# Causal convolution of 31 taps: two channel blocks on VectorE and two on ScalarE with GpSimd, in place of three and one

## The chip, the cores and the metric

The kernel runs on one core of a Trainium2 chip. The metric is the time of one execution on the device, in microseconds; times before are the median of three runs, and the profile is of one more execution.

## The reference, cut to what matters

Two transformer layers are computed in float32 for 512 tokens of width 1024. The change lies in the first part of the first layer: a hybrid of a sparse attention (here DSA) and a gated depthwise convolution, whose outputs are put side by side and go through `w_out`.

```python
h = rmsnorm(x, norm_mix_g)
q, k, v, qi, ki, wi, glu = split(h @ w_in)
a_out = dsa_attention(rope(q), rope(k), v, rope(qi), rope(ki), wi)   # 8 heads, 4 query blocks
ga, gg = jnp.split(glu, 2, axis=-1)          # 512 channels each
u = ga * sigmoid(gg)
u = causal_dwconv(u, conv_b_w, conv_b_b)     # 31 taps, each channel by itself
b_out = silu(layernorm(u, ln_b_g, ln_b_b))   # mean and variance over the 512 channels
x = x + jnp.concatenate([a_out, b_out], axis=-1) @ w_out
```

Then come a cross attention to `mem`, a feed-forward layer, and the whole second layer, none of which the change touches.

## The kernel before, in words

Each engine has its own hand-written program (`block.sync`, `block.gpsimd`, `block.scalar`, `block.vector`, `block.tensor`), and they meet at semaphores only. The order of the work on an engine is the order of its program.

**Weights.** Every large product is made of float32 parts. A chunk of weights (128x1024) is loaded by the sync engine into one of two buffers `weights_raw`. ScalarE casts it to `weights_high` (`high`, L574; it waits for the load, and for TensorE to be done with the chunk two before). GpSimd subtracts to get `weights_low` (`low`, L520; it waits for ScalarE's cast). TensorE waits for `weight_low` of a chunk and runs its matmuls (L1478, or L1637 for the value chunks). So each chunk goes load, ScalarE, GpSimd, TensorE, with two buffers.

**The stage of the change.** After the sixteen chunks of `w_in`, all engines run a common numbering of 37 steps (`DSA_STEPS`). A step holds, on TensorE: the logits of a head and query block (L1660), the transposes of the probabilities of the head two steps back (L1667), in steps 0 to 15 one chunk of the weights for the keys (8 chunks "kc", 24 matmuls each) and values (8 chunks "vc", 12 matmuls each) of the cross attention, and probability times value of the head three steps back (L1683). VectorE scales and masks the logits (L1116), ScalarE takes the exponential (L708) and copies the transposed probabilities to SBUF (L717).

**The convolution.** It is laid into these steps as filler. The 512 channels are four blocks of 128 partitions, and a tap is one multiply-add over 128x512. Blocks 0, 1 and 2 are VectorE's: 93 taps, four to a step (`CONV`, `taps_before`, L1083 to L1091), each one instruction that reads `glu` and a weight column and adds to a PSUM bank `aux[5]`; the last of a block writes `conv`. Block 3 is done by two engines: ScalarE multiplies `glu` by the weight into one of two buffers `product` (`conv_product`, L686 to L694; the buffers share memory with a tensor `rel`, so the profile names them `rel`), and GpSimd adds it to `conv[:, 3]` in place (`conv_tap`, L531 to L535). The add of tap k waits for product k and for the add before; product k waits for add k-2, whose buffer it takes. `products_before` says which products belong to a step: one in each of the steps 0 to 15, then 14 in steps 16 to 23. GpSimd's own order is written out: the sixteen `low` of steps 0 to 15, one add after each, then the last fifteen adds in a row (L549 to L553).

**What waits for the convolution.** In step 26 (`LN_MEAN`) TensorE waits for all taps of all blocks (L1696, L1697) and sums `conv` over the channels (L1699); the layer norm, its SiLU and the start of the product with `w_out` follow in steps 26 to 36. Everything behind that wait in TensorE's program waits too. Before the taps, VectorE multiplies each block of `glu` with its gate: block 3 first (L1102, which releases ScalarE's first product), then block 0, and blocks 1 and 2 when their taps begin (L1097).

## Time and profile before

| | us |
|---|---|
| median of 3 runs | 1474.32 (1473.62 to 1474.35) |
| the profiled execution | 1474.19 |
| its span from first to last instruction | 1472.5 |
| TensorE busy in the span | 1392.9 (95%) |
| VectorE busy | 843.7 (57%) |
| GpSimd busy | 580.7 (39%) |
| ScalarE busy | 554.3 (38%) |

The profiled execution takes 1.7 us more than its span, and 0.13 us less than the median. Over the whole span TensorE is busy almost all the time, but a busy share is a mean over stages with different limits; the stage of the change lies between 143 and 300 us. Times below are microseconds from the start of the span. An instruction's length and the distance between two starts are different things: on GpSimd the next start can come a little before the end of the last instruction, or a little after.

### The profile page before, as it was taken

What the parts mean: (1) busy time and instruction counts of PE and PEld (TensorE: products, weight loads), DVE (VectorE), ACT (ScalarE), POOL (GpSimd) and SP (SyncE); (2) the same over time, 40 slices, a digit from 0 to 9 for tenths busy, and PEclk for the clock granted to TensorE, in tenths of its full rate; (3) what the DMA queues carried; (4) which work ended last, traced back from release to release, by engine and by line L of the source; (5) the groups of instructions that cost most, each with busy time, mean ns of one, the idle gap of its engine ahead of it and who ended that gap; (6) DMA issues with size and microseconds to landing.
All of it is one profiled execution on the core that took longest, in us unless ns stands there. A gap on an engine that the chain in (4) does not pass through costs nothing.

```text
span 1472.5 us, 18113 instructions
## 1 busy us (share of the span) xinstructions
PE 1392.9 (95%) x6180; PEld 1109.5 (75%) x6180; DVE 843.7 (57%) x1135; ACT 554.3 (38%) x862; POOL 580.7 (39%) x262
## 2 busy tenths in 40 slices
PE   6799989999989999999999988998899999999997
PEld 5477855778768888888888865665788888888885
DVE  3898885264356777777642468887663433333232
ACT  6424664533334323223232234545442233223221
POOL 3146983033223444444444332221144444444341
PEclk9899995699999999999999999999899999999998
DMA  4122320022113222223322221111022232223221
GB/s 169 44 79 93 129 101 1 0 78 79 58 43 100 85 100 100 94 91 105 104 95 95 86 86 57 37 44 46 27 92 96 89 100 100 96 92 115 98 86 70
DMA packets 31294, 120.07 MB, mean 82 GB/s; under 512 B 3472, under 2 KB 3600, under 8 KB 31248
## 3 DMA queue, kind: packets, MB, share of 16 engines
q1 hardware_dynamic: 30816, 118.50, 23.8%
q10 hardware_dynamic: 432, 0.96, 0.2%
q8 instruction: 29, 0.48, 0.1%
q14 instruction: 17, 0.14, 0.0%
HBM read 117.35 MB, written 2.10 MB: 81 GB/s over the span
## 4 chain that ended last, share of the span: by engine, by line
issue 47%; PE 38%; POOL 10%; DVE 3%; ACT 1%; DMA 1%; POOLq 0%; SPq 0%; DVEq 0%; ACTq 0%
PE acc L1478 33%; POOL weights_low L520 10%; PE acc L1637 1%; PE aux L1660 1%; DVE aux L1090 1%; DMA x_tok<-x 1%; PE aux L1611 0%; PE aux L1683 0%; PE aux L1667 0%; PE aux L1565 0%; PE aux L1892 0%; POOLq L525 0%; ACT weights_high L574 0%; DVE kv L1029 0%; DVE masked L1116 0%
## 5 line engine op out<-in xcount | busy, mean ns | idle before, releaser
L520 POOL TENSOR_TENSOR weights_low<-weights_raw,weights_high 128x1024 fp32r<-128x1024 f32 (+1 forms) x204 | 528.1, 2589 | 854.8 <-ACT weights_high L574 846.2
L574 ACT CAST weights_high<-weights_raw 128x1024 fp32r<-128x1024 f32 (+1 forms) x202 | 222.2, 1100 | 574.2 <-PE acc L1478 560.4
L1478 PE MATMUL acc<-a_high,weights_high 128*128 128x512 f32 x1056 | 424.3, 402 | 3.6 <-DVE a_low L995 1.5
L1478 PE MATMUL acc<-a_high,weights_low 128*128 128x512 f32 x1056 | 413.7, 392 | 0.0
L1478 PE MATMUL acc<-a_low,weights_high 128*128 128x512 f32 x1056 | 413.5, 392 | 0.0
L1478 PEld LDWEIGHTS acc<-a_high,weights_high 128*128 128x128 f32 x1056 | 200.2, 190 | 52.0 <-issue 5.5
L1478 PEld LDWEIGHTS acc<-a_low,weights_high 128*128 128x128 f32 x1056 | 199.8, 189 | 42.3 <-issue 3.1
L1478 PEld LDWEIGHTS acc<-a_high,weights_low 128*128 128x128 f32 x1056 | 199.4, 189 | 42.2
L1478 PE MATMUL acc<-h_high,weights_high 128*128 128x512 f32 x352 | 137.8, 392 | 0.0
L1478 PE MATMUL acc<-h_high,weights_low 128*128 128x512 f32 x352 | 137.2, 390 | 0.0
L1478 PE MATMUL acc<-h_low,weights_high 128*128 128x512 f32 x352 | 137.2, 390 | 0.0
L1185 DVE TENSOR_TENSOR square_sum<-square_sum,square 128x512 f32<-128x512 f32 x44 | 106.0, 2408 | 41.4 <-ACT square L755 21.0
L1175 DVE TENSOR_TENSOR residual<-acc,residual 128x512 f32 (+1 forms) x40 | 27.6, 690 | 159.2 <-PE acc L1478 158.8
L1264 DVE TENSOR_TENSOR h_low<-work,h_high 128x512 f32 x44 | 88.6, 2014 | 39.7 <-ACT h_high L816 39.7
L1258 DVE TENSOR_TENSOR work<-acc,row_factor 128x512 f32<-128x512 f32 x44 | 30.4, 692 | 105.5 <-PE acc L1478 105.5
L1478 PEld LDWEIGHTS acc<-h_high,weights_low 128*128 128x128 f32 x352 | 66.1, 188 | 13.8
L1478 PEld LDWEIGHTS acc<-h_high,weights_high 128*128 128x128 f32 x352 | 66.1, 188 | 13.5
L1478 PEld LDWEIGHTS acc<-h_low,weights_high 128*128 128x128 f32 x352 | 66.2, 188 | 13.3
L1090 DVE SCALAR_TENSOR_TENSOR aux<-glu,par,aux 128x512 f32<-128x512 f32 x87 | 65.7, 755 | 2.3
L813 ACT ACTIVATE work<-work 128x512 f32<-128x512 f32 x44 | 27.8, 631 | 97.5 <-DVE work L1255 93.9
L1253 DVE SCALAR_TENSOR_TENSOR work<-gated,par,work 128x512 f32<-128x512 f32 x22 | 55.4, 2520 | 3.3 <-DVE work L1251 3.3
L534 POOL TENSOR_TENSOR conv<-conv,rel 128x512 f32<-128x512 f32 x30 | 39.2, 1307 | 11.2 <-ACT rel L693 10.2
(319 smaller groups left out, 1801.3 us busy)
## 6 DMA issues: line engine op xcount, KB each, us to landing
weights_raw<-w SPq DMA_DIRECT2D x172, 512.0 KB, 3.2
weights_raw<-w SPq DMA_DIRECT2D x32, 704.0 KB, 4.0
x_tok<-x SPq DMA_DIRECT2D x4, 512.0 KB, 7.7
out<-y_tok SPq DMA_DIRECT2D x4, 512.0 KB, 3.7
x_tok<-mem SPq DMA_DIRECT2D x2, 512.0 KB, 10.2
lru_weights<-blockdiag ACTq DMA_DIRECT2D x1, 512.0 KB, 3.3
sine<-positions ACTq DMA_DIRECT2D x1, 256.0 KB, 6.8
par<-params ACTq DMA_DIRECT2D x1, 164.5 KB, 4.8
```

The source lines that it names most:

```text
L520: g.tensor_tensor(weights_low[:, s, 0:cols], weights_raw[:, s, 0:cols], weights_high[:, s, 0:cols].bitcast(F32), ALU.subtract).then_inc(we ...
L534: g.tensor_tensor(conv[:, 3], conv[:, 3], product[:, k % 2], ALU.add).then_inc(last_conv_steps, 1)
L574: a.copy(weights_high[:, s, 0:cols], weights_raw[:, s, 0:cols]).then_inc(weight_high, 1)
L813: a.activation(work[:, 0], work[:, 0], ACT.Silu).then_inc(silu_ready, 1)
L1090: ins = v.scalar_tensor_tensor(dst, src, weight, aux[5][:], ALU.mult, ALU.add)
L1175: v.tensor_tensor(residual[:, bass.ds(n, 1)].rearrange("p a n -> p (a n)"), acc[:, s], residual[:, bass.ds(n, 1)].rearrange("p a n -> p (a ...
L1185: v.tensor_tensor(total_, total_, squares, ALU.add).then_inc(summed, 1)
L1253: own.then(v.scalar_tensor_tensor(work[:, 0], gated[:, 1:1 + T], dcol("fconv_w", c + 1), work[:, 0], ALU.mult, ALU.add))
L1258: v.tensor_tensor(work[:, 1], acc[:, 1], row_factor[:], ALU.mult).then_inc(tile_out[1], 1)
L1264: v.tensor_tensor(at(dst_low, i), work[:, 1], at(dst_high, i).bitcast(F32), ALU.subtract).then_inc(operand_low, 1)
L1478: last = t_.matmul(acc[:, bank, 0:cols], w[:, s, wide], x_[:, k0 + k, 0:cols], start=start and k == opens and n == 0, stop=stop and k == c ...
L1637: last = t_.matmul(acc[:, b], x_[:, 2 * part + k, rows], w[:, s, wide], start=part == 0 and k == 0 and p_ == 0, stop=part == 3 and k == 1 ...
```

## The change

Block 2 goes from VectorE to ScalarE with GpSimd. `CONV` has blocks 0 and 1 (62 taps), three to a step. A new list `PRODUCTS` has block 3, then block 2 (62 products). The first product of each block writes `conv` with the bias and needs no add, so GpSimd makes 60 adds. The waits count adds by `adds_before`, and still hold a product until the add two before it is done. The products are spread evenly over steps 0 to 24, and GpSimd's adds follow the same table, with two or three behind each `low`. VectorE multiplies blocks 3 and 2 of `glu` with their gates first. TensorE's wait in step 26 is for the 60 adds.

```diff
-        CONV = [(n, k) for n in range(3) for k in range(TAPS)]
+        CONV = [(n, k) for n in range(2) for k in range(TAPS)]
+        PRODUCTS = [(n, k) for n in (3, 2) for k in range(TAPS)]
...
         def taps_before(step):
 
-            return min(4 * min(step, CONV_STEPS) if step < CONV_STEPS else len(CONV), len(CONV))
+            return min(3 * min(step, CONV_STEPS) if step < CONV_STEPS else len(CONV), len(CONV))
+
+        def adds_before(i):
+
+            return sum(k > 0 for _, k in PRODUCTS[:i])
...
         def products_before(step):
 
-            return min(step + 1 if step <= 2 * KB else
-                       2 * KB + 1 + (step - 2 * KB) * (TAPS - 2 * KB - 1) // (CONV_STEPS - 2 * KB), TAPS)
+            return min(1 + step * len(PRODUCTS) // (CONV_STEPS + 1), len(PRODUCTS))
...
-            def conv_tap(k):
-
-                pool.wait_ge(products, k + 1)
-                if k > 1:
-                    pool.wait_ge(last_conv_steps, k - 1)
-                g.tensor_tensor(conv[:, 3], conv[:, 3], product[:, k % 2], ALU.add
+            def conv_tap(i):
+
+                n, k = PRODUCTS[i]
+                if k == 0:
+                    return
+                pool.wait_ge(products, i + 1)
+                if i > 1:
+                    pool.wait_ge(last_conv_steps, adds_before(i))
+                g.tensor_tensor(conv[:, n], conv[:, n], product[:, i % 2], ALU.add
                                 ).then_inc(last_conv_steps, 1)
...
             for c in range(CHUNK["kc"] + 2, CHUNK["out"] + 2):
                 low(c // 2, c % 2, KB * P)
-                conv_tap(c - CHUNK["kc"] - 1)
-            for k in range(CHUNK["out"] - CHUNK["kc"] + 1, TAPS):
-                conv_tap(k)
+                step = c - CHUNK["kc"] - 2
+                for i in range(products_before(step), products_before(step + 1)):
+                    conv_tap(i)
+            for i in range(products_before(CHUNK["out"] - CHUNK["kc"]), len(PRODUCTS)):
+                conv_tap(i)
...
-            def conv_product(k):
-
-                src, weight = glu[:, 3, k:k + T], col("conv_w", 3 * TAPS + k)
+            def conv_product(i):
+
+                n, k = PRODUCTS[i]
+                src, weight = glu[:, n, k:k + T], col("conv_w", n * TAPS + k)
                 if k == 0:
-                    act.wait_ge(glu_ready, 1)
-                    ins = a.activation(conv[:, 3], src, ACT.Identity, scale=weight, bias=col("conv_b", 3))
+                    act.wait_ge(glu_ready, 4 - n)
+                    ins = a.activation(conv[:, n], src, ACT.Identity, scale=weight, bias=col("conv_b", n))
                 else:
-                    if k >= 3:
-                        act.wait_ge(last_conv_steps, k - 2)
-                    ins = a.activation(product[:, k % 2], src, ACT.Copy, scale=weight)
+                    if i >= 2:
+                        act.wait_ge(last_conv_steps, adds_before(i - 1))
+                    ins = a.activation(product[:, i % 2], src, ACT.Copy, scale=weight)
...
-            v.tensor_tensor(glu[:, 3, TAPS - 1:TAPS - 1 + T], glu[:, 3, TAPS - 1:TAPS - 1 + T], gate[:, 3],
-                            ALU.mult).then_inc(glu_ready, 1)
+            for n in (3, 2):
+                v.tensor_tensor(glu[:, n, TAPS - 1:TAPS - 1 + T], glu[:, n, TAPS - 1:TAPS - 1 + T], gate[:, n],
+                                ALU.mult).then_inc(glu_ready, 1)
...
-                    pe.wait_ge(last_conv_steps, TAPS - 1)
+                    pe.wait_ge(last_conv_steps, adds_before(len(PRODUCTS)))
```

The order on GpSimd, steps 13 to 15 and the adds after them, before (L520 is `low`, L534 the add):

```order
L534 TENSOR_TENSOR conv<-conv,rel 128x512
L520 TENSOR_TENSOR weights_low<-weights_raw,weights_high 128x1024
L534 TENSOR_TENSOR conv<-conv,rel 128x512
L520 TENSOR_TENSOR weights_low<-weights_raw,weights_high 128x1024
L534 TENSOR_TENSOR conv<-conv,rel 128x512 x15
```

And now, for steps 12 to 15 and after (L524 is `low`, L541 the add):

```order
L541 TENSOR_TENSOR conv<-conv,rel 128x512 x2
L524 TENSOR_TENSOR weights_low<-weights_raw,weights_high 128x1024
L541 TENSOR_TENSOR conv<-conv,rel 128x512 x2
L524 TENSOR_TENSOR weights_low<-weights_raw,weights_high 128x1024
L541 TENSOR_TENSOR conv<-conv,rel 128x512 x3
L524 TENSOR_TENSOR weights_low<-weights_raw,weights_high 128x1024
L541 TENSOR_TENSOR conv<-conv,rel 128x512 x24
```

Behind the first fifteen `low` stand 36 adds in place of 15, and behind the sixteenth 24 in place of 15. The sixteen `low` keep their places among themselves.

The order on ScalarE in one step of the key chunks, before (`rel` is the product, L574 the cast of a chunk):

```order
L708 ACTIVATE prob,small<-masked,small 128x128
L717 COPY probT<-aux 128x128
L574 CAST weights_high<-weights_raw 128x1024
L674 COPY kcT<-acc 128x256
L693 ACTIVATE rel<-glu,par 128x512
```

And now, a step with three products:

```order
L718 ACTIVATE prob,small<-masked,small 128x128
L727 COPY probT<-aux 128x128
L583 CAST weights_high<-weights_raw 128x1024
L683 COPY kcT<-acc 128x256
L703 ACTIVATE rel<-glu,par 128x512 x3
```

The step's cast stands before its products, so the products of a step stand before the next step's exponential and cast.

## Rows read from the trace of the kernel before

**Rows 1.** Busy time by engine in five stretches of core 0 (first row: the columns).
```profile
core 0: us, PE busy (x) PEld busy (x) DVE busy (x) ACT busy (x) POOL busy (x), PEclk, DMA share, GB/s
155.00:174.50 19.50, 19.39 (x148) 17.93 (x148) 17.10 (x31) 13.44 (x32) 18.23 (x10) 1.00 0.38 132
174.50:205.40 30.90, 28.69 (x136) 22.19 (x136) 24.93 (x46) 18.40 (x39) 25.86 (x15) 1.00 0.36 121
205.40:241.00 35.60, 29.87 (x105) 19.08 (x104) 31.28 (x55) 21.53 (x48) 24.15 (x17) 0.65 0.13 43
241.00:251.30 10.30, 10.30 (x34) 6.87 (x33) 2.10 (x6) 3.61 (x9) 1.27 (x1) 0.50 0.00 1
251.30:300.00 48.70, 47.38 (x197) 35.25 (x198) 14.80 (x30) 23.25 (x39) 0.00 (x0) 0.70 0.00 0
```

**Rows 2.** Timeline of VectorE: start, length, operation, [idle before it].
```profile
213.64 0.55 DVE L1116 CUSTOM_DVE_ANT_0 masked<-aux,score 128x384 f32<-128x384 f32 x1
...
217.15 0.55 DVE L1116 CUSTOM_DVE_ANT_0 masked<-aux,score 128x384 f32<-128x384 f32 x1
```

**Rows 3.** Timeline of TensorE around the mean of the layer norm.
```profile
243.20 2.07 PE L1660 MATMUL aux<-kT,qT 64*128 64x512 f32 x2
...
247.20 2.07 PE L1660 MATMUL aux<-kT,qT 64*128 64x512 f32 x2
...
250.12 1.38 PE L1683 MATMUL aux<-v_tok,probT 128*128 128x64 f32 x6
251.29 4.69 PE L1699 MATMUL acc<-conv,ones 128*128 128x512 f32 x8
```

**Rows 4.** Timeline of GpSimd, beginning, middle and end of the taps.
```profile
147.27 2.37 POOL L520 TENSOR_TENSOR weights_low<-weights_raw,weights_high 128x1024 fp32r<-128x1024 f32 x1 [5.13 <-ACT weights_high L574]
149.58 1.29 POOL L534 TENSOR_TENSOR conv<-conv,rel 128x512 f32<-128x512 f32 x1
150.81 2.39 POOL L520 TENSOR_TENSOR weights_low<-weights_raw,weights_high 128x1024 fp32r<-128x1024 f32 x1
...
173.20 1.74 POOL L534 TENSOR_TENSOR conv<-conv,rel 128x512 f32<-128x512 f32 x1
174.89 2.41 POOL L520 TENSOR_TENSOR weights_low<-weights_raw,weights_high 128x1024 fp32r<-128x1024 f32 x1
177.25 1.27 POOL L534 TENSOR_TENSOR conv<-conv,rel 128x512 f32<-128x512 f32 x1
...
219.51 2.67 POOL L534 TENSOR_TENSOR conv<-conv,rel 128x512 f32<-128x512 f32 x2 [0.93 <-ACT rel L693]
...
239.66 2.67 POOL L534 TENSOR_TENSOR conv<-conv,rel 128x512 f32<-128x512 f32 x2 [0.89 <-ACT rel L693]
```

**Rows 5.** Groups by line, 143 to 243 us: count, busy, mean ns, idle before.
```profile
L1090 DVE SCALAR_TENSOR_TENSOR aux<-glu,par,aux 128x512 f32<-128x512 f32 x87 | 65.7, 755 | 2.3
L534 POOL TENSOR_TENSOR conv<-conv,rel 128x512 f32<-128x512 f32 x30 | 39.2, 1307 | 11.2 <-ACT rel L693 10.2
```

**Rows 6.** Timeline of ScalarE, one step of the middle.
```profile
186.59 0.72 ACT L693 ACTIVATE rel<-glu,par 128x512 f32<-128x512 f32 x1
187.21 0.49 ACT L708 ACTIVATE prob<-masked,small 128x256 f32<-128x256 f32 x1
...
187.70 0.35 ACT L717 COPY probT<-aux 128x256 f32<-128x256 f32 x1
189.54 1.05 ACT L574 CAST weights_high<-weights_raw 128x1024 fp32r<-128x1024 f32 x1 [1.49 <-PE acc L1637]
```

**Rows 7.** Timeline of VectorE: two products of the gated unit (glu).
```profile
142.91 0.69 DVE L1102 TENSOR_TENSOR glu<-glu,gate 128x512 f32<-128x512 f32 x1 [6.65 <-ACT gate L658]
...
172.70 1.10 DVE L1097 TENSOR_TENSOR glu<-glu,gate 128x512 f32<-128x512 f32 x1
```

**Rows 8.** Chain that ended last, 147 to 300 us: start, length, what.
```profile
149.78 5.13 PE acc L1478 x24
...
155.59 2.88 PE acc L1478 x24
159.30 2.88 PE acc L1478 x24
...
174.85 3.00 PE acc L1637 x12
186.70 2.75 PE acc L1637 x12
...
241.14 59.91 issue
```

## The prediction

> **What bounds the kernel now.** I read the busy table by stretches first [rows 1]. From 155 to 174.5 us (steps with key chunks) TensorE is busy 19.39 of 19.5 us: it sets the pace. GpSimd, at 18.23, has just as little room. In the value chunks, to 205.4 us, TensorE still has 28.69 of 30.9. From 205.4 to 241 us, where no chunks are left, VectorE is the fullest engine (31.28 of 35.6), TensorE has idle time (29.87), and GpSimd is busy for 24.15. VectorE's timeline shows the pace there: two masks start 3.51 us apart, with nothing idle ahead of either [rows 2], and four taps of 0.755 us each [rows 5] fill most of that. So VectorE's load costs something, but only in the last third.
>
> Then the place where it all meets. GpSimd's last pair of adds starts at 239.66 and takes 2.67 [rows 4], so block 3 is done at 242.33. TensorE's sum for the mean starts at 251.29, straight behind its own work of the steps before (a step every 4.00 us, then probability times value from 250.12) [rows 3]. The adds are thus 8.96 us early, and that is all the slack that they have. The chain that ended last agrees: up to 241.14 its pieces are in this stage, and what follows is one piece of 59.91 us in which nothing is waited for that the profile shows [rows 8]. After the mean GpSimd does nothing until 300 us, and VectorE only 14.80 of 48.7 us [rows 1]: no work can be given back there.
>
> **The change part by part.**
>
> *VectorE loses 31 taps*: 31 x 0.755 = 23.4 us of busy time. Three taps and a mask of 384 columns make about 0.55 + 3 x 0.77 = 2.9 us a step where there were 3.5. VectorE stops being the pace of any step. That gain counts only if nothing else holds the mean. Its upper bound is TensorE's idle time in the two stretches, (30.9 - 28.69) + (35.6 - 29.87) = 7.9 us [rows 1].
>
> *ScalarE gains 31 products*: 31 x 0.72 = 22.3 us, and is busy for 18.40 of 30.9 and 21.53 of 35.6 us now [rows 1, 6]. Busy time is there. The order matters more: a product waits for the add two before it, and the next step's exponential and cast stand behind it. In a step with three products the third waits for the step's first add. From there ScalarE needs 0.62 to the exponential, 0.49 to the copy, 0.35 for it, 1.05 for the cast [rows 6], together 2.51 and about 0.15 of handing over; GpSimd meanwhile does two adds, 2 x 1.40 = 2.80 (below). The cast is ready 0.15 us before GpSimd needs it. I cost it at nothing, covered by those two adds; if they were shorter, it would show.
>
> *GpSimd gains 30 adds, and this is the term that decides.* Its work is one row now, without a hole to hide in, so I add it up from starts, not lengths [rows 4]. The first `low` starts at 147.27 as before: ahead of it only two products of `glu` instead of one stand on VectorE (0.69 us more [rows 7]), while ScalarE is still on its way to the first exponential; cost 0 to 0.7, I take 0. Then:
> - 16 `low`, each 2.36 to the next start (174.89 to 177.25): 37.8 us.
> - 15 adds with a `low` behind them, 1.23 each (149.58 to 150.81): 18.5 us.
> - 44 adds with another add behind them. That add waits for the one before to end. A pair takes 2.67 and one alone 1.27, so the distance is 1.40 us: 61.6 us. It is 2.67 both at 219.51, while VectorE runs its taps, and at 239.66, when VectorE has none left: a quieter VectorE doesn't make adds shorter.
> - the last add: 1.27 us.
> - one collision: the add at 173.20 took 1.74 instead of 1.27 beside VectorE's product of `glu` at 172.70, which itself took 1.10 instead of 0.69 [rows 7]. Two such products fell among the adds before, one does now: 0.5 us.
>
> That is 119.7 us, and the last add ends at 147.27 + 119.7 = 267.0.
>
> For the price of an add there is a second source. The Trainium skill, GPSIMD Engine Reference, section "Elementwise — side-by-side cycle accounting", gives 4497 ns for an add of 2048 float32 elements a partition; an estimate by proportion is 1.12 us for 512, and with 60 adds at that distance the sum would end at 252.3. The rows have the same operation at the same size, 1.27 long and 1.40 apart in a row, so the sum goes by them.
>
> *The chunks are slowed, at no cost.* A step takes GpSimd 2.36 + 1.23 + 1.4 x 1.40 = 5.6 us, where TensorE's is 3.71 now for a key chunk (155.59 to 159.30) and 3.95 for a value chunk (174.85 to 186.70, three steps) [rows 8]. TensorE will stand idle about a third of steps 1 to 15, for `weights_low`. That is not added: the mean waits for GpSimd's last add anyway.
>
> *To the mean.* The last product may start when the third-last add ends, 2 x 1.40 = 2.8 us before the last one does. From its start: 0.62 to the exponential of step 25, 0.49 to the copy, 0.35 for it [rows 6], then probability times value, 1.17 to the mean [rows 3], with some 0.4 of handing over: 3.0 us, so the mean starts about 0.2 behind the last add, at 267.2. Before: 251.29. Difference 15.9 us.
>
> *Small waits.* GpSimd may stand now and then where the product comes late (steps with the copies of `vc` or of the attention's output). Lower bound 0; upper bound the wait that its adds have now, 10.2 us [rows 5]. I take 1.1, near the lower end, since that wait arose in steps that VectorE held up.
>
> *After the mean* (48.7 us) nothing is moved; TensorE is at 0.70 of its full clock on average there [rows 1], and where its changes fall may shift by a us or two.
>
> Sum: 15.9 + 1.1 = 17.0 us. 1474.19 + 17.0 = 1491.2, and against the median, which is 0.13 higher, 1491.3.
>
> **The rivals.**
>
> *Product and add in lockstep.* ScalarE reaches its products late in every step of the tail, because the exponential waits for a mask; GpSimd has only two products ahead of it. For it: the adds wait for products for 10.2 us today [rows 5], over the last 15 adds. With 22 adds there it would be 10.2 x 22/15 = 15 us: 1506. Against it: those masks were late by VectorE's four taps, and 2.9 us a step is now less than the 2.4 x 1.40 = 3.4 that the adds need. It decides once VectorE's step is over 3.4 us.
>
> *TensorE's clock.* Standing idle, TensorE falls to the lower of its levels (0.50 granted from 241 to 251.3 us [rows 1], that is 1.2 GHz of 2.4). After a pause a key chunk took 5.13 us from 149.78 on, instead of 2.88 [rows 8]. If it stayed there, steps would take 2.25 us more for the chunk and some 0.4 for the small products, 6.4 us with a key and 6.6 with a value chunk, against GpSimd's 5.6. With six and eight of them that is 5 + 8 = 13 us, an upper bound, since two buffers of weights let one engine run ahead: 1504. Against it: that slow chunk had no gap in it, and the next took 2.88 again; and a TensorE slower than GpSimd has no gaps. It decides where TensorE's step is over 5.6 us.
>
> *The relief pays: faster.* VectorE is the pace from 205.4 to 241 us, and is relieved; if the adds fit into GpSimd's time, the mean moves forward by TensorE's idle 7.9 us: 1466.4. The point from which this decides is the adds' price: the mean at 243.4 leaves 243.4 - 147.3 - 37.8 = 58.3 us for 60 adds, 0.97 each. The nearest row is VectorE's own 0.69 for such an operation [rows 7]; none of GpSimd's is under 1.27. The Trainium skill, Perfetto Trace Analysis, section "Optimizing Scalar/DVE Operations", says that with VectorE saturated it may make sense to move work to ScalarE or even GpSimd; by that rule the change is right, and this is the case in which the time follows it.
>
> *No change.* Were an add 1.1 us from the next (VectorE's product beside GpSimd took 1.10 [rows 7]), the end would be at 147.3 + 37.8 + 66 = 251.1, and the mean where it was: 1474 to 1476. This is also where the estimate from the GPSIMD Engine Reference leads: 252.3, some 1.5 us later than before.
>
> **How the numbers follow.** A measurement of this kernel can tell about 0.2%, 2.9 us, from no change. Chances: the sum 0.80, lockstep 0.08, clock 0.06, relief 0.03, no change 0.03. The first three are slower, so slower 0.94, same 0.03, faster 0.03. If the adds in a row lost their gap (1.27 for 1.40, 44 x 0.13 = 5.7 us), the sum would be 1485.6; I go down to 1486.5, and up to 1500, which holds most of the 10.2 us of late products and a us or two of the clock. The full rivals at 1504 and 1506 lie outside.
>
> **What would show it.** In the new profile: 60 adds back to back, with few us of idle before them; distances of 1.40 in a row; the last ending near 267, and the mean right behind it, near 268. VectorE's waits for TensorE's logits should grow, TensorE should wait for `weights_low` in steps 1 to 15, about 1.9 us in each, and GpSimd be busy near 38 + 78 us between 147 and 267. The stretch from the mean to 300 should keep its 48.7 us. The forecast is wrong if adds wait for products by more than some 3 us in total, if an add is under 1.2 us, if a step of TensorE with a chunk is longer than GpSimd's, or if the mean is not the first thing that waits for the last add.

## The result, and the profile after

| | before | after |
|---|---|---|
| median of 4 runs, us | 1474.34 (1473.62 to 1474.55) | 1498.38 (1496.30 to 1501.49) |
| ratio | | 1.016 (1.0143 to 1.0177) |
| the profiled execution, its span | 1474.19, 1472.5 | 1497.59, 1495.9 |
| last add of block 3, or 2, ends | 242.33 | 271.03 |
| the mean starts on TensorE | 251.29 | 275.57 |
| from there to the end of the span | 1221.2 | 1220.3 |

The change makes the kernel 1.6% slower. The profiled executions are 23.4 us apart, and the mean of the layer norm is 24.3 us later: all of the loss lies ahead of it. Forecast were 1491.3 and 17.0 us.

The page of the kernel after, busy time by engine:

```profile
PE 1403.3 (94%) x6180; PEld 1114.0 (74%) x6180; DVE 821.4 (55%) x1104; ACT 575.0 (38%) x893; POOL 617.0 (41%) x292
```

Against before, VectorE has lost 22.3 us, ScalarE has gained 20.7 and GpSimd 36.3. The work has moved as meant; no engine is fuller than TensorE, and the time is worse. The stretches tell more (TensorE, weight load, VectorE, ScalarE, GpSimd, clock):

```profile
155.00:174.50 19.50, 16.31 (x115) 15.30 (x114) 9.88 (x20) 11.52 (x25) 18.64 (x13) 0.91 0.35 109
174.50:205.40 30.90, 24.10 (x105) 19.24 (x105) 14.80 (x28) 18.01 (x37) 28.53 (x19) 0.83 0.26 86
205.40:241.00 35.60, 25.43 (x104) 17.83 (x102) 17.05 (x34) 22.04 (x43) 31.61 (x21) 0.83 0.28 89
240.00:271.00 31.00, 28.69 (x88) 18.41 (x87) 12.05 (x27) 23.32 (x48) 27.89 (x22) 0.50 0.01 3
251.30:277.00 25.70, 25.29 (x74) 16.15 (x75) 6.16 (x17) 16.86 (x35) 17.75 (x14) 0.50 0.00 1
```

In the first three, TensorE has lost 3.1, 4.6 and 4.4 us of busy time against [rows 1], and GpSimd is the fullest engine in each. In the last two the picture turns: TensorE has little idle time again (2.3 of 31.0 us, 0.4 of 25.7), at half the clock.

The whole way of TensorE from 147 us to its step 16, the first without a chunk, is longer by 21.6 us. Before, and after:

```profile
147.00:208.88 61.88, 56.78 (x325) 48.14 (x325) 52.29 (x95) 37.51 (x86) 54.52 (x30) 0.94 0.36 120
```
```profile
147.00:230.44 83.44, 64.83 (x325) 54.10 (x326) 40.80 (x80) 50.15 (x103) 76.54 (x48) 0.84 0.28 89
```

Idle time makes 13.5 us of it: 18.6 after, 5.1 before. The other 8.1 us are the same 325 matmuls at a lower granted clock, 0.84 on average for 0.94. Of the idle time, 10.1 us are five waits for `weights_low` (before: one, of 3.1), and 7.5 us are waits for ScalarE's copies (`probT` 3.3, `kcT` 3.0, `vc` 1.2).

GpSimd's timeline of the kernel after (L524 is `low`, L541 the add; in brackets idle time before it):

```profile
147.11 2.36 POOL L524 TENSOR_TENSOR weights_low<-weights_raw,weights_high 128x1024 fp32r<-128x1024 f32 x1 [5.13 <-ACT weights_high L583]
149.43 2.71 POOL L541 TENSOR_TENSOR conv<-conv,rel 128x512 f32<-128x512 f32 x2
...
192.71 2.42 POOL L524 TENSOR_TENSOR weights_low<-weights_raw,weights_high 128x1024 fp32r<-128x1024 f32 x1 [1.36 <-ACT weights_high L583]
...
217.40 2.37 POOL L524 TENSOR_TENSOR weights_low<-weights_raw,weights_high 128x1024 fp32r<-128x1024 f32 x1 [1.58 <-ACT weights_high L583]
...
221.86 1.27 POOL L541 TENSOR_TENSOR conv<-conv,rel 128x512 f32<-128x512 f32 x1 [0.84 <-ACT rel L703]
223.55 2.41 POOL L524 TENSOR_TENSOR weights_low<-weights_raw,weights_high 128x1024 fp32r<-128x1024 f32 x1 [0.43 <-ACT weights_high L583]
...
237.29 33.74 POOL L541 TENSOR_TENSOR conv<-conv,rel 128x512 f32<-128x512 f32 x24
```

This is the row that the prediction added up. It ends at 237.29 + 33.74 = 271.03 and is 123.92 us long. The four waits in brackets behind its start come to 1.36 + 1.58 + 0.84 + 0.43 = 4.21; without them it is 119.71, and 119.7 was forecast. The last 24 adds are (33.74 - 1.27) / 23 = 1.41 us apart.

TensorE around the mean, after (compare [rows 3]):

```profile
263.48 2.07 PE L1671 MATMUL aux<-kT,qT 64*128 64x512 f32 x2
...
267.48 2.07 PE L1671 MATMUL aux<-kT,qT 64*128 64x512 f32 x2
...
271.49 2.07 PE L1671 MATMUL aux<-kT,qT 64*128 64x512 f32 x2
...
274.40 1.38 PE L1694 MATMUL aux<-v_tok,probT 128*128 128x64 f32 x6
275.57 5.00 PE L1710 MATMUL acc<-conv,ones 128*128 128x512 f32 x6
```

The steps follow each other at 4.00 us with no idle time, as in [rows 3], and the mean stands behind them, 4.54 us after the last add. So it does not wait for the adds, as it does not before; TensorE itself has become late. The logits of its step 16, before and after:

```profile
208.88 0.91 PE L1660 MATMUL aux<-kT,qT 64*128 64x384 f32 x2
```

```profile
230.44 0.91 PE L1671 MATMUL aux<-kT,qT 64*128 64x384 f32 x2
```

From there to the mean it is 42.4 us before and 45.1 now.

**Where the four waits begin.** ScalarE of the kernel after, from the last key chunk to the first value chunk:

```profile
183.58 0.72 ACT L703 ACTIVATE rel<-glu,par 128x512 f32<-128x512 f32 x1 [2.85 <-POOL conv L541]
184.21 0.39 ACT L718 ACTIVATE prob<-masked,small 128x128 f32<-128x128 f32 x1
...
184.74 1.04 ACT L583 CAST weights_high<-weights_raw 128x1024 fp32r<-128x1024 f32 x1
185.68 0.37 ACT L683 COPY kcT<-acc 128x256 f32<-128x256 f32 x1
...
191.59 1.04 ACT L583 CAST weights_high<-weights_raw 128x1024 fp32r<-128x1024 f32 x1 [3.67 <-PE acc L1648]
```

and TensorE beside it:

```profile
182.79 0.33 PE L1678 MATMUL aux<-ident,prob 128*128 128x128 f32 x1
186.15 0.76 PE L1648 MATMUL acc<-weights_high,m_high 128*128 128x512 f32 x1 [3.03 <-issue]
186.71 0.63 PE L1648 MATMUL acc<-weights_high,m_low 128*128 128x512 f32 x1
...
192.62 0.40 PE L1648 MATMUL acc<-weights_high,m_low 128*128 128x512 f32 x1
```

The step's third product takes the buffer of its first, so it waits 2.85 us for GpSimd's add, and all of ScalarE's program waits behind it: the exponential, the cast, and the copy of `kcT`, which ends at 186.05. TensorE's first value chunk starts 0.10 behind that end; it needs both halves of `acc`. (The profile gives "issue" here; that the copy is what it waited for is read from the two times and from the program. The profile of e3, below, names the copy at the same place: `PE acc L1648 <- ACT kcT L683: 4.4, 1, 4.4`.) TensorE stood still for 3.03 us, and after that the same matmul takes 0.63 us instead of 0.40; the granted clock of 185 to 190 us is 0.50, which is 1.2 GHz of 2.4. The chunk takes 5.2 us where it took 2.75 [rows 8], so the cast of 191.59 waits 3.67 us for it, and GpSimd's `low` at 192.71 waits 1.36. At 210 us it goes the same way with the copies of `vc`: 1.21 us on TensorE, 2.86 on ScalarE, 1.58 on GpSimd. Two key chunks, from 166.04 and 177.46 us, have matmuls at the lower clock too (0.41 us instead of 0.28), each behind a wait of 2.3 to 2.5 us for `weights_low`.

Waits of the kernel after, 143 to 276 us (total, times, longest):

```profile
DVE masked L1127 <- PE aux L1671: 55.8, 21, 6.8
ACT rel L703 <- POOL conv L541: 34.2, 30, 2.8
...
PE aux L1694 <- ACT probT L727: 5.9, 3, 2.1
...
POOL conv L541 <- ACT rel L703: 0.8, 1, 0.8
```

ScalarE waits for GpSimd 34.2 us, and the adds wait for products once, 0.8 us: of the pair, GpSimd is the slow one. In steps 16 to 19 TensorE waits 5.9 us for `probT`, which stands on ScalarE behind products that wait for adds.

### The profile page after: what moved, and what is told of

Read it like the earlier page. It is cut to its first block, busy times and chain, and to the rows that moved or that the text cites. A ratio compares the mean times of both kernels' runs of the same rounds, so it can differ in the third digit from the quotient of the medians.

```text
span 1495.9 us, 18173 instructions
## 1 busy us (share of the span) xinstructions
PE 1403.3 (94%) x6180; PEld 1114.0 (74%) x6180; DVE 821.4 (55%) x1104; ACT 575.0 (38%) x893; POOL 617.0 (41%) x292
## 4 chain that ended last, share of the span: by engine, by line
issue 47%; PE 33%; POOL 16%; DVE 2%; ACT 1%; DMA 1%; POOLq 0%; SPq 0%; DVEq 0%; ACTq 0%
PE acc L1489 31%; POOL weights_low L524 10%; POOL conv L541 5%; DMA x_tok<-x 1%; PE aux L1622 0%; PE aux L1576 0%; POOLq L529 0%; PE aux L1903 0%; ACT weights_high L583 0%; DVE kv L1039 0%; DVE kv L1047 0%; PE aux L1605 0%; ACT a_high L600 0%; DVE turned L1040 0%; DVE y_tok L1460 0%
## 5 line engine op out<-in xcount | busy, mean ns | idle before, releaser
L524 POOL TENSOR_TENSOR weights_low<-weights_raw,weights_high 128x1024 fp32r<-128x1024 f32 (+1 forms) x204 | 527.2, 2584 | 847.2 <-ACT weights_high L583 838.7
L541 POOL TENSOR_TENSOR conv<-conv,rel 128x512 f32<-128x512 f32 x60 | 76.8, 1280 | 7.0 <-ACT rel L703 0.8
L1489 PEld LDWEIGHTS acc<-h_low,weights_high 128*128 128x128 f32 x352 | 66.1, 188 | 13.5
L703 ACT ACTIVATE rel<-glu,par 128x512 f32<-128x512 f32 x60 | 42.5, 722 | 34.4 <-POOL conv L541 34.2
```

Source lines behind the costliest of these rows:

```text
L524: g.tensor_tensor(weights_low[:, s, 0:cols], weights_raw[:, s, 0:cols], weights_high[:, s, 0:cols].bitcast(F32), ALU.subtract).then_inc(we ...
L541: g.tensor_tensor(conv[:, n], conv[:, n], product[:, i % 2], ALU.add).then_inc(last_conv_steps, 1)
L703: ins = a.activation(product[:, i % 2], src, ACT.Copy, scale=weight)
L1489: last = t_.matmul(acc[:, bank, 0:cols], w[:, s, wide], x_[:, k0 + k, 0:cols], start=start and k == opens and n == 0, stop=stop and k == c ...
```

## The experiments

In the profiled executions the part of the span behind the mean varies by up to 10 us, so the table gives it beside the mean. The first four columns are of one profiled execution. The runs were made on several chips, on which the kernel before had medians from 1474.34 to 1476.38 us, so kernels are compared by the ratio, which is against the kernel before on the same chip.

| | step 16 starts | last add ends | mean starts | span behind it | median | ratio (95%) |
|---|---|---|---|---|---|---|
| before | 208.88 | 242.33 | 251.29 | 1221.2 | 1474.34 | 1 |
| after | 230.44 | 271.03 | 275.57 | 1220.3 | 1498.38 | 1.016 (1.0143 to 1.0177) |
| e1 narrow adds | 232.06 | 265.59 | 272.16 | 1220.3 | 1494.03 | 1.0126 (1.0106 to 1.0147) |
| e2 relief only | 209.90 | 239.40 | 248.36 | 1226.1 | 1470.93 | 0.9976 (0.9964 to 0.9988) |
| e3 alternate | 227.92 | 266.73 | 271.60 | 1218.9 | 1492.36 | 1.012 (1.0104 to 1.0137) |
| e4 two per step | 219.34 | 267.43 | 267.82 | 1224.8 | 1493.67 | 1.0127 (1.011 to 1.0144) |
| e9 one per step | 209.97 | 277.19 | 277.58 | 1218.7 | 1498.37 | 1.0159 (1.0142 to 1.0176) |
| e8 alternate, two | 225.44 | 268.71 | 269.47 | 1218.2 | 1492.54 | 1.012 (1.0103 to 1.0137) |
| e10 e8, glu first | 217.02 | 260.29 | 261.04 | 1217.8 | 1485.18 | 1.0077 (1.0061 to 1.0093) |
| e5 after, dense tail | 230.94 | 271.75 | 272.54 | 1216.0 | 1492.35 | 1.0137 (1.0103 to 1.017) |
| e6 before, dense tail | 209.35 | 243.30 | 248.88 | 1224.3 | 1473.23 | 0.9987 (0.9974 to 0.9999) |
| e7 before, dense all | 209.24 | 243.17 | 248.77 | 1220.6 | 1472.16 | 0.9976 (0.9966 to 0.9987) |
| e11 share six taps | 208.69 | 241.76 | 249.22 | 1223.1 | 1474.01 | 0.9992 (0.9983 to 1.0001) |
| e12 e11, dense all | 208.58 | 243.58 | 248.12 | 1220.3 | 1470.16 | 0.9974 (0.9961 to 0.9987) |

**e1: the 30 adds of block 2 over one column instead of 512.** The rest of block 2's sum is left out.

```diff
-                g.tensor_tensor(conv[:, n], conv[:, n], product[:, i % 2], ALU.add
+                w = T if n == 3 else 1
+                g.tensor_tensor(conv[:, n, 0:w], conv[:, n, 0:w], product[:, i % 2, 0:w], ALU.add
```

> The changed kernel, with the 30 adds of block 2 on GpSimd cut from 512 columns to 1 (the convolution of block 2 is left incomplete, all waits stand). Theory A (GpSimd's adds set the mean, ScalarE's 31 extra products and VectorE's relief cost nothing by themselves): GpSimd is free by some 240 us, the mean starts where TensorE's own steps end, at or a little before the 251.3 of the kernel before; time 1466 to 1475. Theory B (it is ScalarE, held behind its products, that costs): ScalarE still makes 62 products in the same order, so a good part of the 24 us stays: 1485 or more.

A narrow add takes 0.19 us, and yet the mean comes only 3.4 us earlier than after the change. The low number, which was the one of my theory, is missed. The rival's number is met, but without its cause. TensorE of this kernel shows another:

```profile
252.90 1.65 PE L1672 MATMUL aux<-kT,qT 64*128 64x384 f32 x2
...
256.48 1.65 PE L1672 MATMUL aux<-kT,qT 64*128 64x384 f32 x2
...
264.07 2.07 PE L1672 MATMUL aux<-kT,qT 64*128 64x512 f32 x2
...
268.08 2.07 PE L1672 MATMUL aux<-kT,qT 64*128 64x512 f32 x2
...
272.16 4.58 PE L1711 MATMUL acc<-conv,ones 128*128 128x512 f32 x5
```

After a wait of 1.98 us for `probT` at 236.9, TensorE goes on to the mean without a gap, in steps of 3.58 and then 4.01 us; from step 16 at 232.06 to the mean it is busy for 38.12 of 40.10 us. The 30 wide adds of block 3 all lie in steps 0 to 12 and hold the chunks as before; once TensorE is late there, its own tail is the path.

**e2: the kernel before, with 62 taps on VectorE in threes and nothing given to the others.** 30 of block 2's 31 taps are left out; its first one writes `conv`.

```diff
-        CONV = [(n, k) for n in range(3) for k in range(TAPS)]
+        CONV = [(n, k) for n in range(2) for k in range(TAPS)] + [(2, 0)]
...
-            return min(4 * min(step, CONV_STEPS) if step < CONV_STEPS else len(CONV), len(CONV))
+            return min(3 * min(step, CONV_STEPS) if step < CONV_STEPS else len(CONV), len(CONV))
...
-                    ins = v.tensor_scalar(aux[5][:], src, weight, col("conv_b", n), ALU.mult, ALU.add)
+                    ins = v.tensor_scalar(aux[5][:] if n < 2 else conv[:, n], src, weight, col("conv_b", n), ALU.mult, ALU.add)
```

> The kernel before, with 30 of the 31 taps of block 2 left out on VectorE (only its first tap is made; the convolution is incomplete), three taps a step, nothing moved to another engine. It prices the relief of VectorE alone. If VectorE set the pace of steps 12 to 23, the mean comes up to 7.9 us sooner: about 1466 to 1468. If TensorE at its lower clock (3.58 us a step, 4.00 in the last ones) is the bound right behind it, the gain is 0 to 3 us: 1471 to 1474.

The time fell between the two expectations, at the edge of the upper. The mean starts 2.9 us earlier: this is all that VectorE's relief is worth. Its steps near the mean are 4.00 us apart (logits at 240.27 and 244.27), which is TensorE's own pace, so the idle time that it had before is not the gain to be had.

**e3: blocks 3 and 2 by turns.** Neighbouring adds then write different blocks, and one need not wait for the other.

```diff
-        PRODUCTS = [(n, k) for n in (3, 2) for k in range(TAPS)]
+        PRODUCTS = [(n, k) for k in range(TAPS) for n in (3, 2)]
...
-                    pool.wait_ge(last_conv_steps, adds_before(i))
+                    pool.wait_ge(last_conv_steps, adds_before(i - 1))
```

> The changed kernel with the products and adds of blocks 3 and 2 in turn instead of one block after the other, so that an add waits for the add two before it and no longer for the one just issued. Theory A (GpSimd's row of adds is the bound, and 0.13 to 0.17 us between two adds are the wait for the one before): the distance in a row falls from 1.41 to about 1.25, over 44 distances 6 to 7 us, unless TensorE's clock or ScalarE's casts take them: GpSimd ends near 264 to 266, time 1491 to 1494. If the distance is GpSimd's own turnaround: 1.41 as before and 1498.

The time is as expected, 1492.36; the last add ends at 266.73, 0.7 us later than the expected stretch. GpSimd of e3:

```profile
234.31 14.79 POOL L541 TENSOR_TENSOR conv<-conv,rel 128x512 f32<-128x512 f32 x12
```

(14.79 - 1.27) / 11 = 1.23 us apart instead of 1.41: the handing over from an add to the next is what is saved. The mean is 4.9 us behind the last add, so here too TensorE's tail (its steps from 16 on) sets it.

**e4 and e9: the same adds, placed later.** Two products a step in the steps with chunks (e4), or one (e9), and the rest in the tail. The edit of e4, and of e9:

```diff
-            return min(1 + step * len(PRODUCTS) // (CONV_STEPS + 1), len(PRODUCTS))
+            return min(1 + 2 * step if step <= 2 * KB else
+                       33 + (step - 2 * KB) * 29 // (CONV_STEPS + 1 - 2 * KB), len(PRODUCTS))
```
```diff
-            return min(1 + step * len(PRODUCTS) // (CONV_STEPS + 1), len(PRODUCTS))
+            return min(1 + step if step <= 2 * KB else
+                       17 + (step - 2 * KB) * 45 // (CONV_STEPS + 1 - 2 * KB), len(PRODUCTS))
```

> The changed kernel with two products in each of steps 0 to 15 and the other 29 in steps 16 to 24, where it has two and three in turn. The number of adds is the same. Theory A1 (GpSimd's 4.2 us of waits in steps 9 to 14 come from the third product of a step, behind which ScalarE's copies out of PSUM, and so TensorE's first and fifth value chunk, are late): waits of GpSimd for casts fall from 4.2 to under 1.5 us, the last add ends 3 to 4 us sooner (267 to 268), time 1494 to 1496. Rival A2 (TensorE falls to its lower clock in any case when GpSimd is the slower, and the waits come from that): waits of 3 us and more stay, 1497 to 1499.

> The changed kernel with one product and one add in each of steps 0 to 15, as before the change, and the other 45 products in steps 16 to 24. Two theories of the result so far. Theory G (GpSimd's total is a floor for the mean): fifteen adds lie beside the chunks, which keep the old pace, so TensorE reaches step 16 at about 209 us again, but 45 adds at 1.41 us follow from about 212 us: last add near 276, mean right behind it, time 1498 to 1502. Theory T (what costs is only that the chunk steps are slowed, and TensorE then has its steps 16 to 26 of some 40 us to do): with step 16 at 209 the mean comes near 251 again and the time is 1474 to 1478.

GpSimd of e4, and then of e9:

```profile
222.90 2.36 POOL L525 TENSOR_TENSOR weights_low<-weights_raw,weights_high 128x1024 fp32r<-128x1024 f32 x1
225.22 42.21 POOL L542 TENSOR_TENSOR conv<-conv,rel 128x512 f32<-128x512 f32 x30
```
```profile
235.03 42.16 POOL L542 TENSOR_TENSOR conv<-conv,rel 128x512 f32<-128x512 f32 x30 [0.83 <-ACT rel L704]
```

Without a third product in a step, no `low` of e4 waits behind the first, and the last add ends at 267.43, as expected, and where the prediction had put it for the change (267.0). The mean is 0.4 behind it. The time, 1493.67, is 0.3 below what was expected. This is the kernel that the prediction had described. The mean is 7.75 us earlier than after the change, but the median only 4.7: the span behind the mean is longer by 4.5, and why is not shown. e9 came out as its first theory said (1498.37). TensorE is as fast through the chunks as before the change (step 16 at 209.97), GpSimd's 45 remaining adds are the path alone, and the mean is later than in any other: to unload the chunks does not help when GpSimd then stands idle in them.

**e5, e6, e7: what TensorE's clock is worth.** Five more matmuls of 128x512 in each of the steps 17 to 25 (e5 on the kernel after, e6 on the one before) and in 27 to 33 also (e7, before). They add work whose result nobody uses.

```diff
+        WARM, WARM_PASSES = range(17, 26), 5
...
+                if step in WARM:
+                    if step == WARM[0]:
+                        pe.wait_ge(weight_high, CHUNK["out"] + 1)
+                        pe.wait_ge(tile_out[1], TILE["out"] // 2)
+                    for _ in range(WARM_PASSES):
+                        t_.matmul(acc[:, 1] if step < LN_MEAN else aux[5][:], weights_high[:, 0, 0:P],
+                                  weights_high[:, 0, P:P + T], start=True, stop=True)
```

> The changed kernel with five extra dense matmuls (512 columns, result unused) at the end of each of TensorE's steps 17 to 25, to keep its clock up. In the changed kernel the mean starts 4.5 us after the last add, straight behind TensorE's own steps at the lower clock (3.58 to 4.01 us each). If the clock is what delays it: granted clock near 1.0 in the tail, mean within 1 us of the last add at 271, time 1493 to 1495. If the extra matmuls don't raise the clock: they add 5 x 0.43 us a step at the lower one, the mean comes 10 us and more later, 1508 or more.

> The kernel before with the same five extra matmuls in each of steps 17 to 25. In the kernel before the adds are done 9 us ahead of the mean, and VectorE's taps 12.8 us. If TensorE's lower clock holds the mean there too: mean near 241 to 245 instead of 251.3 (VectorE's taps then are the pace), time 1465 to 1469. If VectorE alone is the pace of steps 16 to 23 and the clock costs only in the last three steps: 1470 to 1472. If the clock isn't raised: 1484 or more.

> The kernel before with five extra dense matmuls in TensorE's steps 17 to 25 and also in 27 to 33, the part behind the mean, where TensorE at the lower clock is busy for 20.3 of 21 us (266 to 287). If the clock is the bound there: that part gets some 8 us shorter on top of the 2.4 of e6, time 1463 to 1467. If what bounds it is the chain through the variance and ScalarE's SiLU, the extra matmuls only add: 1473 to 1480.

The stretch before the mean in e5, and TensorE in two of its steps:

```profile
240.00:271.00 31.00, 31.00 (x136) 19.72 (x135) 12.06 (x27) 23.69 (x49) 27.85 (x23) 0.87 0.02 9
```
```profile
267.02 1.12 PE L1672 MATMUL aux<-kT,qT 64*128 64x512 f32 x2
...
269.04 1.40 PE L1711 MATMUL acc<-weights_high 128*128 128x512 f32 x5
270.38 1.12 PE L1672 MATMUL aux<-kT,qT 64*128 64x512 f32 x2
```

With 1.4 us more work in it a step takes 3.36 us, not 4.00, as the granted clock is 0.87 on average and not 0.50. The mean is 0.8 behind the last add: GpSimd sets it again, as expected, and the lower clock was what held it. The time, 1492.35, is 0.6 below the expected stretch, and the four runs of e5 lie far apart (1490.19 to 1501.23). On the kernel before (e6), the mean moves 2.4 us forward; the ratio is 0.9987, and the time of 1473.23 lies in none of the stretches that were expected, next to that of 1470 to 1472.

e7 missed too: neither did the part behind the mean get 8 us shorter, nor the time rise to 1473. TensorE's first matmul with the convolution's half of `w_out`, before and in e7, and TensorE from the mean up to it (before; e7; the extra matmuls of e7 alone):

```profile
286.25 0.77 PE L1478 MATMUL acc<-a_high,weights_high 128*128 128x512 f32 x1
283.51 0.39 PE L1479 MATMUL acc<-a_high,weights_high 128*128 128x512 f32 x1
```
```profile
251.29:286.25 34.96, 33.64 (x135) 23.91 (x136) 11.35 (x24) 19.26 (x32) 0.00 (x0) 0.65 0.00 0
248.77:283.51 34.74, 32.63 (x167) 23.60 (x166) 11.43 (x24) 20.65 (x35) 0.00 (x0) 0.90 0.00 1
248.77:283.51 34.74, 9.32 (x30) 5.87 (x30) 0.90 0.00 1
```

The granted clock rises from 0.65 to 0.90, and the kernel's own matmuls take 23.3 us instead of 33.6; but the extra ones take 9.3, and the stretch is as long as before. So e7 doesn't tell whether the lower clock or the chain through the variance holds this part: what the clock gives back, the extra matmuls use up.

**e8 and e10: e3 and e4 together, then with the last product of `glu` moved.** e8 has the diffs of both. e10 is e8 with block 1's product of `glu` with its gate in step 0 instead of ahead of its taps:

```diff
+                if step == 0:
+                    glu_product(1)
...
-                    if CONV[i][1] == 0 and i:
-                        glu_product(CONV[i][0])
```

(The first tap of a block, too, now waits for the tap before it; that line is not shown.)

> Both schedules together: blocks 3 and 2 in turn, two products in each of steps 0 to 15. If the floor is GpSimd's row of work, it ends near 147.3 + 16 x 2.36 + 60 x 1.25 = 260 us plus some waits, TensorE reaches step 16 near 217 and needs 40 us from there (257), so the mean starts at 260 to 262 and the time is 1483 to 1487. If TensorE's tail of steps is the longer (45 us and more, as in the changed kernel): mean at 262 to 266, 1487 to 1490.

> The kernel of e8 (blocks 3 and 2 in turn, two products a step), with VectorE's product of block 1's glu and gate moved to step 0, ahead of GpSimd's first instruction. In e8 that product, with two inputs in SBUF, took 12.52 us at 188.16, while GpSimd ran without a pause from 188.04 to 200.13, and GpSimd then waited 5.3 + 2.1 + 0.8 us. If VectorE was locked out by GpSimd's unbroken reads, the product takes 0.7 us now, GpSimd's last add ends near 262, the mean starts at 262 to 263, and the time is 1483 to 1486. If the 12.5 us have another cause, they turn up elsewhere (another VectorE operation with two SBUF inputs, or the same): 1489 to 1493 as e8. If the other rival of e8's expectation holds, TensorE's tail of 42 us behind step 16: mean at 259 to 264, which does not tell the two apart.

e8 missed: 1492.54, above both of its stretches. VectorE of e8 shows why, beside GpSimd of e8:

```profile
188.16 12.52 DVE L1108 TENSOR_TENSOR glu<-glu,gate 128x512 f32<-128x512 f32 x1
```
```profile
188.04 2.53 POOL L542 TENSOR_TENSOR conv<-conv,rel 128x512 f32<-128x512 f32 x2
...
197.66 2.47 POOL L542 TENSOR_TENSOR conv<-conv,rel 128x512 f32<-128x512 f32 x2
205.41 2.37 POOL L525 TENSOR_TENSOR weights_low<-weights_raw,weights_high 128x1024 fp32r<-128x1024 f32 x1 [5.28 <-ACT weights_high L584]
```

One product that takes 0.69 us elsewhere [rows 7] takes 12.52. It ends at 200.68, 0.55 behind the first moment (200.13) at which GpSimd's row breaks. VectorE's mask, ScalarE's exponential (7.39 us of waiting) and its cast stand behind it, and GpSimd waits 5.28, then 2.09 and 0.80 for casts, 8.2 us in all. e10 puts the product where GpSimd isn't yet busy:

```profile
L1109 DVE TENSOR_TENSOR glu<-glu,gate x2: 685/687/689, 144.4 to 145.4; 128x512 f32<-128x512 f32 x2
```

It takes 0.69, the last add ends 8.4 us earlier than in e8, and the time is as expected, 1485.18: GpSimd's unbroken row had cost it the 8.2 us. It is the fastest way found to share two blocks, and still 0.8% slower than the kernel before.

**e11 and e12: only six taps of block 2 to ScalarE with GpSimd**, in the place of 31; e12 adds the dense matmuls of e7.

```diff
+        SHARED = 6
-        CONV = [(n, k) for n in range(2) for k in range(TAPS)]
-        PRODUCTS = [(n, k) for n in (3, 2) for k in range(TAPS)]
+        CONV = [(2, k) for k in range(TAPS - SHARED)] + [(n, k) for n in range(2) for k in range(TAPS)]
+        PRODUCTS = [(3, k) for k in range(TAPS)] + [(2, k) for k in range(TAPS - SHARED, TAPS)]
...
```

VectorE makes the first 25 taps of block 2 ahead of all others, and GpSimd's adds to it wait for them. Three things change besides: VectorE's 87 taps are spread evenly over the steps, the products go back to one in each of steps 0 to 15, and the last product of `glu` stands in step 0, as in e10.

> A share between the two kernels: block 2 is begun by VectorE (its first 25 taps, first of all its work), and only its last six products and adds go to ScalarE and GpSimd, behind block 3; one product in each of steps 0 to 15 as before. GpSimd's six more adds (8.4 us) fit into its 9 us ahead of the mean, the chunk steps keep their pace, and VectorE has 87 taps instead of 93. By the theory so far (cost starts only where GpSimd's row outgrows its slack, and the relief is worth at most the 2.9 us that e2 had for 30 taps): mean at 249 to 251.5, time 1472 to 1475. If any move of adds costs: 1476 or more.

> The kernel of e11 with the extra dense matmuls of e7. If clock and VectorE's load are both behind the pace of steps 16 to 25, the mean comes 1 to 3 us before that of e7, and the time 0 to 3 us below e7's.

e11 is as expected. With six taps the row of GpSimd ends where it did (241.76), TensorE keeps its pace through the chunks (208.69), and the mean gains 2.1 us, of the 2.9 of e2; which of the changes gives them is not told apart. In the time no difference from the kernel before is established. e12's time is 2.0 us below e7's, as expected, but its mean, at 248.12, only 0.65 us earlier where 1 to 3 were expected; what holds it there is open. Its time is 0.26% below that of the kernel before (0.13 to 0.39%), the lowest median of all, though the intervals of e7 and e2 overlap with it.

## Why the prediction was right, and where it was too low

- **The path.** Right in kind: GpSimd's row grew past what TensorE needs, and everything became later with it. It is seen best in e4 and e9, where the mean is 0.4 us behind the last add. In the kernel of the change itself the last link is another, as told below.
- **The sum of the row.** 119.7 forecast, 119.71 measured without the waits; start 147.11 for 147.27. Counting distances between starts (1.23, 1.40, 2.36) and not lengths is why it came out. That it did to 0.01 us is luck: a `low` took 2.33 on average, which makes 0.5 us less over sixteen, and the adds took as much more. The add is 1.27 us long. By the Trainium skill, GPSIMD Engine Reference, section "Elementwise — side-by-side cycle accounting", the estimate is 1.12; that the mean stay about where it was, to which it led, is not borne out.
- **Small waits: 1.1 forecast, 4.2 measured.** Too small, and of another kind: three of the four are not adds that wait for products, but `low` that wait for casts, and one is a late product. The prediction had seen the margin, 0.15 us by which a cast comes ahead of GpSimd behind a third product, and costed it at nothing. It took the steps with the copies of `vc` for a place where products come late, but not for one where TensorE waits for the copies and so delays the next cast. e4, without third products, has none of these waits.
- **To the mean: 0.2 forecast, 4.5 measured. This is the step that failed.** "The chunks are slowed, at no cost" held the mean to be released by the last add whatever TensorE did before. But TensorE reaches step 16 21.6 us late and needs 45.1 us from there; it arrives at 275.57, behind the adds. The prediction had named this among what would make it wrong: a mean that is not the first thing that waits for the last add. (Its other sign, adds that wait for products by more than 3 us, did not come: 0.8 us.) e1 shows it (the 30 adds of block 2 nearly free, mean only 3.4 us earlier), e5 shows the clock's share (0.87 for 0.50 granted, mean 0.8 behind the last add).
- **TensorE in steps 1 to 15.** Forecast were waits for `weights_low` alone, some 1.9 us in each. There are four besides the first chunk's, 7.0 us; the rest of the delay is TensorE's waits for ScalarE's copies and its own matmuls at the lower clock.
- **After the mean: 0.9 us shorter**, forecast unchanged.

Together: 17.0 - 0.16 (first `low`) + 3.11 (waits) + 4.34 (mean) - 0.88 = 23.4, which is what the profiled executions are apart. The direction and most of the size come from the row, as forecast. That the measured time stays inside the stated range is in part luck: the room above the sum was kept for late products (0.8 us came), and was used by late casts and a late TensorE.

**The rivals.** *Lockstep* did not come: adds wait 0.8 us for products, ScalarE waits 34.2 for adds. (By its own terms, 15.9 + 15, its 1506 should be 1505; and adds that end at 252.3 would put the mean 1.2 us later than before, not 1.5.) *TensorE's clock* was partly true: besides the first chunk, which is slow before the change too, four chunks have matmuls at the lower level, and from 147 us to step 16 TensorE is busy for 8.1 us more. GpSimd feels of it, and of the pauses, only the casts that come late, 3.4 us. Most of the tail's ten steps run at the lower level before the change too, and no longer have slack. The row that the prediction cites for the fall of the clock, 241 to 251.3 us, shows a TensorE that is busy for 10.30 of 10.30 us at 0.50, not one that stands idle; the lower level behind an idle stretch is seen at 186 us of the kernel after. *The relief pays* was given 7.9 us at most from TensorE's idle time; e2 measures 2.9; in its last steps TensorE has its own pace of 4.00 us at the lower clock, and takes no more of the relief. The Trainium skill, Perfetto Trace Analysis, section "Optimizing Scalar/DVE Operations", says that moving work to ScalarE or GpSimd may make sense where VectorE is saturated. Here VectorE was the fullest engine from 205.4 to 241 us only, its relief was worth 2.9 us, and the moved block cost 24.3. Six taps fitted (e11); no number between 6 and 31 was run.

What stays open: why the part of the span behind the mean varies between 1216 and 1226 us, and so how much of e4's 7.75 us a longer series would give back. That the third product's wait alone makes TensorE's pause at 183 us is argued from the times; e4, where the pause for `kcT` is 1.0 us, changed the placing of all products at once. And whether TensorE's lower clock holds the part behind the mean.

## What to carry to other kernels

Where a wait joins two engines, work out both ways to it: the row of the engine that gets the work, and the row of the one that waits, from the point at which the first one slows it. Work that is laid as filler into steps with a chain through the same engine costs the chain's pace, and a wait in an engine's program costs whatever stands behind it there, copies too. Extra matmuls that raise TensorE's clock pay only where they take less than they give back: compare the busy time of both, not the clock. Before a whole block is moved, measure what the relieved engine gives back (2.9 us here, of 23.4 us of busy time), and move only what fits.

## What the runs showed of the hardware

- One VectorE product of two SBUF tensors took 12.52 us while GpSimd ran without a break from 188.04 to 200.13 us (e8), 2.33 us in e9, 1.20 in the kernel after, and 0.69 away from GpSimd's work (e10). In e4 it started 0.04 us ahead of a pair of adds: it took 0.69, and the pair 3.23 instead of 2.7. VectorE's taps, which read one tensor of that size from SBUF and one from PSUM, stay at 749 to 757 ns beside the same adds. GpSimd's adds that wait for each other leave a gap of 0.13 us, and adds that don't leave none. The Trainium skill, SBUF — State Buffer, section "Who interferes with whom", says that a VectorE instruction with two SBUF inputs contends with a GpSimd instruction that reads SBUF, and that the contention is an exclusive lock on a shared pair of ports. With the one product that took 12.52 us and ended 0.55 behind the end of GpSimd's row, the trace agrees.
- After TensorE had stood still for 3.03 us, a chunk's matmuls took 0.63 us each instead of 0.40, at a granted clock of 0.50 (185 to 190 us). In the tail of the kernel after it is busy for 28.69 of 31.0 us (240 to 271 us), with small matmuls, and has the same 0.50; with five dense matmuls more in each step it has 0.87 (e5).
